# Pooling stage in pairs of pooling sizes: another order of steps, weights and input fronts

**Trace summary.** The page is one execution under the profiler, slowest core; times in us unless marked ns, Lnnn a source line. Parts: engine busy times, 40 slices in busy tenths (PEclk is TensorE's granted clock), DMA queues, the critical chain, the costliest instruction groups (busy, mean ns, idle before and its releaser), DMA issues.

```text
span 2354.3 us, 47192 instructions; the slowest of 8 cores (2343.8 to 2354.3 us)
## 1 busy us (share of the span) xinstructions
PE 2192.6 (93%) x15355; PEld 1267.9 (54%) x15612; DVE 1530.6 (65%) x1643; ACT 1167.5 (50%) x2155; POOL 1018.9 (43%) x761
## 2 busy tenths in 40 slices
PE   3699999999999999999899999986999899999897
PEld 1246644444764445665566665433666566666543
DVE  1886514577642456555689989587555599899745
ACT  2644312233431234776666666334677666667421
POOL 2510133110023213544688888322354488788700
PEclk8799999999999999999999999998999999999999
DMA  9556445857543572331577867974142278677953
GB/s 180 124 111 139 78 67 116 261 120 120 137 90 61 146 259 68 66 66 37 103 124 122 134 123 124 234 208 141 42 82 51 55 131 134 120 124 119 169 176 143
DMA packets 355259, 288.77 MB, mean 123 GB/s; under 512 B 290128, under 2 KB 306752, under 8 KB 355024
## 3 DMA queue, kind: packets, MB, share of 16 engines
q1 hardware_dynamic: 333408, 207.34, 36.0%
q0 software_dynamic: 21616, 78.39, 21.3%
HBM read 242.31 MB, written 50.33 MB: 124 GB/s over the span
## 4 chain that ended last, share of the span: by engine, by line
PE 79%; DVE 6%; issue 6%; DMA 5%; ACT 2%; POOL 1%; DVEq 0%; SPq 0%; ACTq 0%; POOLq 0%
PE bank L948 27%; PE bank L1371 11%; PE bank L1140 7%; PE bank L1125 6%; PE bank L1357 5%; PE bank L1420 5%; PE bank L1045 5%; PE bank L1403 4%; PE bank L1196 3%; DMA arena<-xs_scratch 2%; DMA wr<-pool_waT 1%; DVE sg L2084 1%; DVE yT L2168 1%; DMA yT<-x 1%; DVE arena L1985 1%
## 5 line engine op out<-in xcount | busy, mean ns | idle before, releaser
L2159 DVE TENSOR_TENSOR_SCAN arena<-arena,bank 128x2048 f32<-128x2048 f32 (+15 forms) x256 | 603.2, 2405 | 79.3 <-ACT arena L1759 79.3
L948 PE MATMUL bank<-hT,wr 128*128 128x512 bf16 x2481 | 568.8, 380 | 15.2 <-DVE sg L2084 6.3
L812 POOL TENSOR_TENSOR arena<-arena 128x2176 bf16<-128x2176 f32 x128 | 488.2, 3814 | 144.6 <-DVE arena L2159 140.9
L1759 ACT ACTIVATE arena<-bank 128x512 f32<-128x512 f32 (+3 forms) x640 | 337.7, 538 | 208.5 <-PE bank L1403 134.3
L948 PEld LDWEIGHTS bank<-hT,wr 128*128 128x128 bf16 x2560 | 247.3, 98 | 303.9 <-issue 20.4
L1371 PE MATMUL bank<-hT,wr 128*128 128x512 bf16 x1478 | 382.3, 380 | 6.3 <-ACT tt L1789 2.4
L1140 PE MATMUL bank<-yT,ow 128*128 128x512 bf16 x1004 | 232.1, 381 | 1.1
L1371 PEld LDWEIGHTS bank<-hT,wr 128*128 128x128 bf16 x1536 | 144.3, 98 | 155.7 <-issue 6.3
L1403 PE MATMUL bank<-arena 128*128 128x512 bf16 (+3 forms) x590 | 201.4, 347 | 12.3 <-ACT arena L1759 11.8
L1125 PE MATMUL bank<-arena,wr 128*128 128x512 bf16 x880 | 205.3, 379 | 1.6 <-DVE arena L1970 0.7
L1970 DVE SCALAR_TENSOR_TENSOR arena<-bank,abT,arena 128x512 f32<-128x512 f32 x120 | 89.0, 750 | 135.5 <-PE bank L1140 131.4
(11 more groups left out here) (182 smaller groups left out, 3147.9 us busy)
## 6 DMA issues: line engine op xcount, KB each, us to landing
arena<-xs_scratch SPq DMA_DIRECT2D x57, 512.0 KB, 6.7
wr<-odd_in_w POOLq DMA_DIRECT2D x56, 512.0 KB, 8.2
arena<-x SPq DMA_DIRECT2D x48, 512.0 KB, 9.0
wr<-even_in_w POOLq DMA_DIRECT2D x32, 512.0 KB, 10.1
y_scratch<-yT SPq DMA_DIRECT2D x64, 256.0 KB, 4.1
xs_scratch<-arena SPq DMA_DIRECT2D x32, 512.0 KB, 3.8
arena<-y_scratch SPq DMA_DIRECT2D x28, 512.0 KB, 8.0
out<-arena SPq DMA_DIRECT2D x28, 512.0 KB, 2.9
```

The lines of the kernel that those rows point to most:

```text
L812: e.tensor_tensor(self.w[m % 3], self.P[m % NP][:, 1:PW + 1], self.P[m % NP][:, 0:PW], op=ALU.subtract).then_inc(s.q_w, 1)
L948: mm = e.matmul(pb[:, :], w[:, kc, :], self.hT[:, kc, tg * 512:(tg + 1) * 512], start=(kc == 0), stop=(kc == 7))
L1759: e.activation(self.P[m % NP][:, base + k0:base + k0 + w], banks[G % 3][:, 0:w], AF.Sigmoid, scale=-QS).then_inc(s.a_g, 1)
L2159: e.tensor_tensor_scan(row, row, bass.AP(one.tensor, one.offset, [[512, 128], [0, hi - lo]]), 1.0, op0=ALU.mult, op1=ALU.mult).then_inc(s. ...
```

**Starting point.**

- time, median of 3 (lowest, highest): 2355.11 us (2354.69, 2355.26)
- the profiled execution: 2355.82 us; span of its slowest core 2354.3 us (cores 2343.8 to 2354.3)
- TensorE busy (matmul): 2192.6 us, 93%
- VectorE busy: 1530.6 us, 65%
- ScalarE busy: 1167.5 us, 50%
- GpSimd busy: 1018.9 us, 43%
- chain that ended last: TensorE 79%, VectorE 6%, issue 6%, DMA 5%
- pooling stage, first sequence: 49.2 to 205.0 us
- TensorE busy and granted clock, 60 to 80 us: 11.04 of 20 us, 0.66
- TensorE busy and granted clock, 80 to 100 us: 13.13 of 20 us, 0.74
- TensorE busy and granted clock, 140 to 160 us: 19.89 of 20 us, 1.00
- TensorE busy and granted clock, 520 to 540 us (second sequence): 19.87 of 20 us, 1.00

**Reference program.**

```python
def pool_mixer(a, pool_w, pool_scale):            # POOL_WINDOWS = (2, 4, 8, 16)
    cs = cumsum(a, axis=1) with a leading zero
    for g, w in enumerate(POOL_WINDOWS):          # 256 channels each
        win_sum = cs[:, t + 1, sl] - cs[:, max(t + 1 - w, 0), sl]
        outs.append(win_sum / min(t + 1, w) - a[..., sl])
    y = einsum('bsgc,gcd->bsgd', stack(outs), pool_w)
    return y * pool_scale

def even_layer(x, c, ...):
    h, gate_res = ada_modulate(x, c, norm_g, ada_w, ada_b)   # silu(c) @ ada_w, RMSNorm, scale, shift
    a, u, v, gate = split(h @ in_w)
    ya = pool_mixer(a, pool_w, pool_scale)
    yb = spatial_gating(u, v, sgu_norm_g, sgu_w, sgu_b)
    y = concatenate([ya, yb]) * silu(gate)
    return x + gate_res * (y @ out_w)
# the odd layer: gated linear attention || stick-breaking attention, then the final RMSNorm
```

**Patch.** The 16 steps are taken in pairs of sizes: for each token group first size 0, then size 1; after all four groups the same with sizes 2 and 3. The carried columns and the carried sum go back into the buffers of the same parity. Fronts, folds, the small `ada` products and weight loads move with it: the front of group 1 into step 0, those of groups 2 and 3 into steps 2 and 4; the fold of size 1 into step 0, of sizes 2 and 3 into steps 3 to 6. For the first sequence, GpSimd issues the gate weights of size 2 after the whole front and those of size 3 after the masking of `sgu_wT`.

```diff
-FOLDS = {1: {0: 0, 1: 1, 2: 2, 3: 3}, 2: {0: 4, 1: 5, 2: 6, 3: 7},
-         4: {1: 0, 2: 1}, 5: {1: 2, 2: 3, 3: 4}, 6: {1: 5, 2: 6, 3: 7},
-         8: {1: 0, 2: 1}, 9: {1: 2, 2: 3, 3: 4}, 10: {1: 5, 2: 6, 3: 7}}
+K_ORDER = tuple((2 * gp + u, tg) for gp in range(2) for tg in range(4) for u in range(2))
+
+FOLDS = {3: (2, 0), 4: (2, 4), 5: (3, 0), 6: (3, 4)}
+
+FRONT_AT = {2: 8, 4: 12}
+
+ADA_AT = ({7: 8, 9: 9, 10: 10, 11: 11}, {1: 0, 2: 1, 3: 2, 4: 3, 5: 4, 6: 5, 7: 6, 8: 7, 9: 8, 10: 9, 12: 10, 13: 11})
...
@@ -329,7 +334,7 @@
             add(("wa", g), d["pool_waT"][g], (s.p_f, 8 * g + 8))
         def pg(b, g):
-            add(("pg", b, g), d["even_in_w"][12 + g], (s.p_g, 2 * (16 * b + 4 * g + 3) + 2))
+            add(("pg", b, g), d["even_in_w"][12 + g], (s.p_g, 2 * (16 * b + 8 * (g // 2) + 6 + g % 2) + 2))
         def oa(l, b):
             src = d["odd_out_w" if l else "even_out_w"][0]
             for n in range(4):
@@ -342,19 +347,19 @@
         pg(0, 0)
         for b in range(NSEQ):
             if b == 0:
-                for g in range(1, 3):
-                    wa(g)
-                    pg(0, g)
-                    ada(0, 7 + g)
+                wa(1)
+                pg(0, 1)
+                wa(2)
                 wa(3)
-                ada(0, 10)
-                pg(0, 3)
-                ada(0, 11)
+                for n in range(8, 12):
+                    ada(0, n)
             else:
-                for n in range(12):
-                    if n in (0, 3, 7, 11):
-                        pg(1, (n + 1) // 4)
+                for g in range(2):
+                    pg(1, g)
+                for n in (0, 1, 2, 3, 8, 9, 4, 5, 6, 7, 10, 11):
                     ada(1, n)
+            for g in range(2, 4):
+                pg(b, g)
             for q in range(4):
                 add(("v", b, q), d["even_in_w"][8 + q], (s.p_v, 2 * NT * (b + 1)))
             for hp in range(4):
@@ -412,7 +417,7 @@
             if i == 4:
                 e.dma_start(out=self.gwr, in_=d["gla_gate_w"]).then_inc(s.gwl, 16)
                 e.dma_start(out=self.gb4, in_=d["gla_gate_b"]).then_inc(s.gbl, 16)
-                e.wait_ge(s.p_ada, 7)
+                e.wait_ge(s.p_ada, 8)
             elif i == 8:
                 e.wait_ge(s.xf[5], 16)
             elif i == 12:
...
@@ -594,20 +599,15 @@
         for n in range(RING, 8):
             self.wload(e, ("ada", 0, n))
         self.wload(e, ("pg", 0, 0))
-        for i in range(4):
-            self.pool_front(e, 0, i)
-        e.wait_ge(s.p_f, 8)
         self.wload(e, ("wa", 1))
-        e.dma_start(out=pw[:, 512:2048], in_=d["pool_w"][:, 512:2048]).then_inc(s.pwl, 16)
-        for i in range(4, 8):
-            self.pool_front(e, 0, i)
+        e.dma_start(out=pw[:, 512:2048], in_=d["pool_w"][:, 512:2048]).then_inc(s.pwr, 16)
         self.wload(e, ("pg", 0, 1))
-        self.wload(e, ("ada", 0, 8))
-        for i in range(8, 12):
+        for i in range(8):
             self.pool_front(e, 0, i)
         self.wload(e, ("wa", 2))
-        self.wload(e, ("pg", 0, 2))
-        for i in range(12, NT):
+        self.wload(e, ("wa", 3))
+        self.wload(e, ("ada", 0, 8))
+        for i in range(8, NT):
             self.pool_front(e, 0, i)
         idf = self.ident_f
...
-            for n in (("pg", 1, 0), ("ada", 1, 0)) if b == 0 else (("qk", 0, 0), ("gv", 0, 0)):
...
@@ -646,22 +646,23 @@
     def pool_half1(self, e, b):
         s, d = self.s, self.d
         if b == 0:
-            self.wload(e, ("ada", 0, 9))
-            self.wload(e, ("wa", 3))
-            self.wload(e, ("pg", 0, 3))
-
+            self.wload(e, ("pg", 0, 2))
+            self.wload(e, ("ada", 0, 10))
             e.wait_ge(s.wTl, 16)
             for h in range(8):
                 e.affine_select(self.wTf[:, h, :], self.wTf[:, h, :], pattern=[[1, 128]], compare_op=ALU.is_ge,
                                 fill=0.0, base=0, channel_multiplier=-1).then_inc(s.q_even, 1)
             e.wait_ge(s.q_even, 8)
             e.tensor_copy(self.wTm, self.wTf).then_inc(s.q_even, 1)
-            self.wload(e, ("ada", 0, 10))
+            self.wload(e, ("pg", 0, 3))
+            self.wload(e, ("ada", 0, 9))
             self.wload(e, ("ada", 0, 11))
         else:
-            for n in range(1, 12):
-                if n in (3, 7, 11):
-                    self.wload(e, ("pg", 1, (n + 1) // 4))
+            for n in range(8):
+                self.wload(e, ("ada", 1, n))
+            for g in range(2, 4):
+                self.wload(e, ("pg", 1, g))
+            for n in range(8, 12):
                 self.wload(e, ("ada", 1, n))
...
@@ -953,12 +954,12 @@
         s, banks = self.s, self.banks
         def fresh(k):
-            if k < NG:
-                e.wait_ge(s.d_ev, NT * b + 4 * k + 4)
-                e.wait_ge(s.a_hT, NT * b + 4 * k + 4)
+            if k < 8 and k % 2 == 0:
+                e.wait_ge(s.d_ev, NT * b + 2 * k + 4)
+                e.wait_ge(s.a_hT, NT * b + 2 * k + 4)
         def S1(k, jjs=(0, 1)):
-            g, tg = divmod(k, NG)
+            g, tg = K_ORDER[k]
             r = 16 * b + k
             fresh(k)
             if tg == 0:
@@ -981,42 +982,45 @@
                 if r >= 2:
                     e.wait_ge(s.a_sg, 2 * (r - 2) + jo + 1)
                 else:
-                    e.wait_ge(s.a_f, 8)
+                    e.wait_ge(s.a_f, 8 + 8 * r)
+                if r == 17:
+                    e.wait_ge(s.d_om, 32)
                 self.pe_proj(e, banks[2 + 2 * (k % 2) + jo], self.wring[slot][:, :, jo * 128:(jo + 1) * 128], tg
                              ).then_inc(s.p_g, 1)
         def fold(k, at):
-            if b == 0 and at in FOLDS.get(k, {}):
-                self.pe_fold(e, k // NG + 1, FOLDS[k][at])
+            if b == 0 and k in FOLDS:
+                g, kb = FOLDS[k]
+                self.pe_fold(e, g, kb + at)
         S2(0)
-        S1(0, (0,))
-        if b == 0:
-            for i in range(4, 8):
-                self.pe_norm(e, 0, i)
-        S1(0, (1,))
+        for jj in range(2):
+            S1(0, (jj,))
+            for kb in range(4 * jj, 4 * jj + 4) if b == 0 else ():
+                self.pe_fold(e, 1, kb)
         for k in range(16):
-            g, tg = divmod(k, NG)
             if k > 0:
                 S2(k, (0,))
                 fold(k, 0)
                 S2(k, (1,))
-            if b == 0 and tg == 2:
-                e.wait_ge(s.a_f, 8 * g + 8 + FOLDS[k][1] if g < 3 else 32)
-                self.pe_ada(e, 0, 8 + g)
-            fold(k, 1)
-            if b == 1 and tg < 3:
-                if k == 0:
+            if k in ADA_AT[b]:
+                if b == 0:
+                    e.wait_ge(s.a_f, 32)
+                elif k == 1:
                     e.wait_ge(s.d_ab, 2)
                     e.wait_ge(s.d_om, 32)
-                self.pe_ada(e, 1, 3 * g + tg)
-            if b == 0 and k < 2:
-                for i in range(4 * k + 8, 4 * k + 12):
-                    self.pe_norm(e, 0, i)
+                self.pe_ada(e, b, ADA_AT[b][k])
+            fold(k, 1)
+            if b == 0 and k in FRONT_AT:
+                for i in range(4):
+                    self.pe_norm(e, 0, FRONT_AT[k] + i)
             if k + 1 < 16:
                 S1(k + 1, (0,))
                 fold(k, 2)
                 S1(k + 1, (1,))
                 fold(k, 3)
+            if b == 0 and k == 0:
+                for i in range(4, 8):
+                    self.pe_norm(e, 0, i)
...
@@ -1472,9 +1476,6 @@
             self.act_fold(e, 0, kb)
         for i in range(4):
             self.act_evac(e, 0, i)
-        for i in range(4, 8):
-            self.act_sq(e, 0, i)
-        self.act_rstd(e, 0, 1)
         for b in range(NSEQ):
             self.act_half1(e, b)
...
@@ -1570,32 +1571,40 @@
                 e.activation(self.sg4[2 * (k % 2) + jo], self.banks[2 + 2 * (k % 2) + jo][:, :], AF.Silu
                              ).then_inc(s.a_sg, 1)
         def fold(k, at):
-            if b == 0 and at in FOLDS.get(k, {}):
-                self.act_fold(e, k // NG + 1, FOLDS[k][at])
+            if b == 0 and k in FOLDS:
+                g, kb = FOLDS[k]
+                self.act_fold(e, g, kb + at)
         S2(0)
-        S1(0)
-        if b == 0:
-            for i in range(4, 8):
-                self.act_evac(e, 0, i)
+        for jj in range(2):
+            S1(0, (jj,))
+            for kb in range(4 * jj, 4 * jj + 4) if b == 0 else ():
+                self.act_fold(e, 1, kb)
         for k in range(16):
             if k > 0:
                 S2(k, (0,))
                 fold(k, 0)
                 S2(k, (1,))
             fold(k, 1)
-            if b == 0 and k < 2:
-                for i in range(4 * k + 8, 4 * k + 12):
-                    self.act_sq(e, 0, i)
-                self.act_rstd(e, 0, k + 2)
+            if b == 0 and k in FRONT_AT:
+                for i in range(4):
+                    self.act_sq(e, 0, FRONT_AT[k] + i)
```

(62 more changed lines are left out.)

**Estimate beforehand.** The prediction took TensorE to bound the kernel and summed -21 us (fewer steps), +16 (later front) and +3 (stall) to -2 us, plus a little from fewer throttled matmuls: 2352 us, 8 times in 10 between 2342 and 2362.

**Outcome.** The edit cost 0.99% of the run time.

Three runs of the changed kernel took 2375.92, 2376.31 and 2382.54 us; a fourth, in which the cores of one die were granted a lower clock, is left out, as are such runs and cores of every kernel below. Against the kernel before the ratio is 1.0099, with a 95% interval of 1.0073 to 1.0124: slower by about 1%, outside the range of the prediction.

A forecast was written before the change was run, and what follows sets the result against it.

The forecast's parts named there:

- That TensorE bounds the kernel: Whole kernel: TensorE sets the time, hardly idling in the second sequence but waiting in the first until about 108 us.
- nothing is to be had in the second sequence: Second sequence's pooling stage: TensorE hardly idles there, so a new order of the same matmuls gives nothing.
- The term for three fewer steps behind the last front: First sequence: only steps 6 to 15 remain after the last front, instead of 3 to 15, worth 21 us.
- The term for the later front: First sequence: five VectorE pooling steps before the last front instead of two put it at 121 us, 16 us later.
- The fear that the weights of size 1 delay `x`: First sequence, front of group 1: weights of size 1 compete with `x`, making that front later; no separate size given.
- The term for the stall at step 9: First sequence: size-3 gate weights come 34 us after the last front, wanted at 27; stall 3 to 7 us, summed as 3.
- the weights of size 2, thought to be late too: First sequence: size 2's weights also come late, counted within the stall of some 3 to 7 us.
- The small gain from fewer throttled matmuls: Fewer matmuls slowed by throttling, a little gained on top of the sum of -2 us; no figure given.
- The strongest way to the other side: Last front slips to 128 us, size-3 weights land after 160 us, step 9 stalls in full: 2361 us; no own chance.
- any time slower by over 0.2%: Whole kernel: outcome slower than the kernel before by over 0.2%, chance 0.26, against 0.41 faster and 0.33 within 0.2%.

**Why the prediction was wrong.**

The prediction said 2352 us, between 2342 and 2362, with a gain of about 2 us as the likeliest. The kernel took 2375.9 to 2382.5 us, 1.0099 [1.0073, 1.0124] times the kernel before. Two terms of its sum failed: how late the last front comes, and what the late weights of size 3 cost.

The main cause: the change puts the fronts of token groups 2 and 3 a pooling step too late, and puts two more weight loads, three in all, behind GpSimd's masking of `sgu_wT`, which can only come after the last front; TensorE, which now needs the weights of the fourth pooling size (size 3) at step 9 and not at step 12, then stood 14.6 us for them. With the three loads put ahead of the mask, the first pooling stage ended 16.1 us sooner (211.5 instead of 227.6 us; before the change 204.8). With the loads left where they are and only the fronts one step earlier, it ended 24.6 us sooner (203.0 us) and the kernel took 2351.45 us. So the late front is the root. Of the 22.8 us by which the stage ends later, 16.1 come through the queue behind it and the 6.7 that are left when the queue is freed are put down to the front directly.

Point by point:

- That TensorE bounds the kernel, that nothing is to be had in the second sequence, and that the whole effect is in the first stage: right. The first stage ended 23.7 us later on the slowest core and the span grew by 20.0; the pooling stage of the second sequence took 115.3 us in both kernels.
- The term for three fewer steps behind the last front, -21 us: nearly right. The 13 steps behind it took 96.2 us before, the 10 steps after the change 73.5 without the stall, 22.7 less, as folds and small products go with the steps.
- The term for the later front failed. It was put at 16 us, with the last front at 121 us, because VectorE has five pooling steps ahead of it. Measured was 133.9 instead of 104.7 us, 29 us later. The reason was wrong as well: VectorE stood idle for 7.2 and 6.9 us before the two fronts. They waited for ScalarE and TensorE. The squares stand in ScalarE's stream behind the SiLU of the same step's gate projections, TensorE's norm matmuls wait for the squares, and the reciprocal root (`rsf`) and the scaling come after. The delay grew from front to front: GpSimd began its part of the front of group 1 at 71.9 us instead of 64.3, 7.6 later, of group 2 20.0 later and of group 3 29.2. With only the squares and norms one step earlier and VectorE left in its place (and the weights of size 3 ahead of the mask), the stage ended at 202.0 us; with VectorE moved too, at 201.4.
- The fear that the weights of size 1 delay `x` did not come true: the four squares of group 1 ran back to back on ScalarE, 63.69 to 67.9 us, without a wait for a transfer.
- The term for the stall at step 9 failed as well. Its mechanism, weights of size 3 behind the mask, was named before the run, but it was put at 3 us and cost 17.3. These weights were put 34 us after the last front and the need for them at 27, a stall of 3 to 7 us; the weights of size 2, thought to be late too, made no wait. The weights of size 3 landed 45.7 us after the last front: the issue came 32.5 us after it, 11.9 of them a wait for `sgu_wT`, and the landing took 13.2 more. What was underrated are SyncE's issues and the two landings. The 34 us left them 20.3 us beside 8.3 for the gate terms and 5.4 for the mask; the issues took 6.1, `sgu_wT` landed after 11.4 and the weights after 13.2, 30.7 in all. TensorE wanted the weights after 31.4. The stall was 14.6 us and the slower matmuls behind it cost 2.7 more: the granted clock was 0.71 from 160 to 180 us, between full speed (2.4 GHz, 1.00 in these numbers) and the lower level (1.2 GHz), and 0.87 in the next 20 us, after TensorE had been idle for 14.6 us.
- The sum with measured terms: -22.7 + 29.0 + 14.6 + 2.7 = 23.6 us, against 23.7 measured on that core.
- The small gain from fewer throttled matmuls did not show. The granted clock was higher early in the stage (0.82 instead of 0.66 from 60 to 80 us), but TensorE then stood 8.4 us for the front of group 1, and from 160 to 200 us the clock was lower than before, where it was 1.00.
- The strongest way to the other side, a last front at 128 us and a full stall at 2361 us, was the right direction and too small; any time slower by over 0.2% had been given a chance of 0.26.

My first explanation after the result fell too. Moving only the late gate weights ahead of the mask changed nothing (2377.8 and 2382.7 us): TensorE then stood 15.7 us, still in step 9, for the next load behind the same mask.

Left open: why the landing of the size-3 weights took 13.2 us in the changed kernel and 7.3 with the fronts one step earlier. SyncE had issued the loads of `sgu_b` and `sgu_norm_g` 1.8 and 1.3 us ahead of it in the slower case and 4 to 5 us behind it in the faster one; that they shared the transfer time was not tried by itself. Also open is why a last front 19 us sooner brings the stage's end so little below that of the kernel before: with the fronts one step earlier and the gate weights of size 3 ahead of the mask, the stage ended 3.4 us sooner than before the change, and the kernel was faster by 0.12% [0.02%, 0.22%], 2.8 us. The trace shows TensorE with the end of step 4 and all of step 5 still to do when the front is there; which order of steps would use it was not tried.

**What to carry to other kernels.**

When work is reordered, follow each queue in program order, not only each engine's load: a load issued by a compute engine is as late as everything ahead of it in that stream, and moving one load out can merely uncover the next one behind the same wait. A chain of small pieces over several engines (square, norm, reciprocal root, scale) starts when its first piece gets its turn; an idle row in front of its last engine says that the engine's load is not the limit. An order that brings the use of a weight block forward must be checked against the latest thing its issue waits for.

**What the runs showed of the hardware that I had not expected.**

In the changed kernel VectorE's scaling of a 128x512 tile (two inputs in SBUF) took 0.69 us alone and 1.75 us while GpSimd scaled the other half of the same front, and its single-input modulation 0.55 and 1.30 us. In the kernel in which VectorE kept its place and came later than GpSimd, its four scalings of group 2 took 0.68 to 0.69 us each and its whole part of that front 5.1 us instead of 8.8. Most of that is paid again, since VectorE's pooling work now meets GpSimd: a scan took 2.36 us instead of 1.28, a copy of 16 columns 1.17 instead of 0.17 and a subtraction 1.50 instead of 0.69. So moving VectorE behind GpSimd hardly costs or saves time here: it moves the slow stretch from the front into the pooling step, and the stage ended at 202.0 us with VectorE behind and at 201.4 with it beside.

The times of the scaling agree with the Trainium skill, page "SBUF — State Buffer", section "SBUF: two separate sides", which says that VectorE and GpSimd share a port pair as an exclusive lock, which a VectorE instruction with two SBUF inputs takes against a GpSimd one that reads SBUF, and that the one which comes second is blocked for the whole instruction.
